# The high and low activation tensors begin 64 and 32 bytes past a multiple of 128

**Profile.** The page is one execution under the profiler, slowest core; times in us unless marked ns, Lnnn a source line. Parts: engine busy times, 40 slices in busy tenths (PEclk is TensorE's granted clock), DMA queues, the critical chain, the costliest instruction groups (busy, mean ns, idle before and its releaser), DMA issues. The chain is left out here.

```text
span 1919.0 us, 26969 instructions
## 1 busy us (share of the span) xinstructions
PE 1880.6 (98%) x10366; PEld 1583.1 (82%) x10366; DVE 786.4 (41%) x1395; ACT 731.9 (38%) x1201; POOL 959.1 (50%) x552
## 2 busy tenths in 40 slices
PE   7999999999999999999999999999999999999998
PEld 4998888888888878978578888888886988876998
DVE  5666543544344235545744101010146871227223
ACT  4324324422221245455846222222254332458235
POOL 2535653555554445475533555554353444557652
PEclk9999999999999999999999999999999999999999
DMA  9555543566656422225522333333232344321232
GB/s 353 163 169 163 169 157 103 180 183 188 194 177 211 140 88 79 80 89 144 159 69 78 99 96 92 96 99 96 80 97 66 90 104 106 88 83 39 69 105 93
DMA packets 222678, 236.71 MB, mean 123 GB/s; under 512 B 15248, under 2 KB 182968, under 8 KB 222312
## 3 DMA queue, kind: packets, MB, share of 16 engines
q1 hardware_dynamic: 217744, 219.31, 37.6%
q10 hardware_dynamic: 4824, 15.88, 2.5%
HBM read 232.36 MB, written 2.79 MB: 123 GB/s over the span
## 5 line engine op out<-in xcount | busy, mean ns | idle before, releaser
L862 POOL TENSOR_TENSOR w_lo<-raw,w_hi 128x1024 fp32r<-128x1024 f32 (+1 forms) x296 | 722.1, 2452 | 493.7 <-ACT w_hi L855 478.8
L1600 PE MATMUL acc<-hh,w_hi 128*128 128x512 f32 (+1 forms) x1472 | 552.4, 375 | 8.8 <-POOL w_lo L862 4.5
L1600 PE MATMUL acc<-hh,w_lo 128*128 128x512 f32 (+1 forms) x1472 | 546.3, 371 | 0.0
L1600 PE MATMUL acc<-hl,w_hi 128*128 128x512 f32 (+1 forms) x1472 | 546.0, 371 | 0.0
L855 ACT ACTIVATE w_hi<-raw 128x1024 fp32r<-128x1024 f32 (+1 forms) x292 | 304.2, 1052 | 404.2 <-DMA raw<-in_ffn_w_down 156.5
L1600 PEld LDWEIGHTS acc<-hh,w_hi 128*128 128x128 f32 x1472 | 277.4, 188 | 66.6 <-issue 16.6
L1600 PEld LDWEIGHTS acc<-hh,w_lo 128*128 128x128 f32 x1472 | 277.4, 188 | 48.2
L1600 PEld LDWEIGHTS acc<-hl,w_hi 128*128 128x128 f32 x1472 | 277.6, 189 | 46.0 <-issue 0.2
L2190 DVE SCALAR_TENSOR_TENSOR ada_wide<-ada_raw,c_act,ada_wide 128x1024 f32<-128x1024 f32 x84 | 153.6, 1829 | 147.0 <-DMA ada_raw<-in_ada_w 116.8
L1600 PE MATMUL acc<-w_hi,hh 128*128 128x256 f32 x672 | 192.0, 286 | 0.0
L1600 PE MATMUL acc<-w_hi,hl 128*128 128x256 f32 x672 | 190.3, 283 | 0.0
(11 more groups left out here) (564 smaller groups left out, 2816.4 us busy)
## 6 DMA issues: line engine op xcount, KB each, us to landing
raw<-in_ffn_w_gu SPq DMA_DIRECT2D x176, 256.0 KB, 3.2
raw<-in_w_in SPq DMA_DIRECT2D x52, 512.0 KB, 3.6
ada_raw<-in_ada_w SPq DMA_DIRECT2D x50, 512.0 KB, 6.3
raw<-in_ffn_w_down SPq DMA_DIRECT2D x44, 512.0 KB, 3.6
raw<-in_a_w_in SPq DMA_DIRECT2D x32, 512.0 KB, 3.6
ada_raw<-in_ada_w ACTq DMA_DIRECT2D x30, 512.0 KB, 5.3
raw<-in_a_w_out SPq DMA_DIRECT2D x16, 512.0 KB, 3.6
ada_raw<-in_kv_ada_w SPq DMA_DIRECT2D x16, 512.0 KB, 5.4
```

The source lines that it names most:

```text
L862: eng.tensor_tensor(w_lo[:, s, part, :], raw[:, s, part, :], w_hi[:, s, part, :].bitcast(F32), ALU.subtract).then_inc(w_split, 1)
L1600: ins = pe.matmul(out, w, x, start=first and n == 0, stop=last and n == len(pairs) - 1, skip_group_check=check)
```

**Old kernel.**

| | before |
|---|---|
| median of three runs | 1922.01 us |
| profiled execution | 1920.68 us, span 1919.0 us |
| TensorE matmuls busy | 1880.6 us (98%), 10366 matmuls |
| TensorE weight loads busy | 1583.1 us (82%) |
| VectorE busy | 786.4 us (41%) |
| ScalarE busy | 731.9 us (38%) |
| GpSimd busy | 959.1 us (50%) |
| mean granted TensorE clock | 0.997 |

**Reference program.**

```python
def swiglu(h, w_gu, w_down):
    gu = h @ w_gu
    g, u = jnp.split(gu, 2, axis=-1)
    return (jax.nn.silu(g) * u) @ w_down
...
        h = modulate(rms_norm(x, pre_ffn_g[layer]), sh_f, sc_f)
        y = swiglu(h, ffn_w_gu[layer], ffn_w_down[layer])
...
        u = rmsnorm(h, norm_in[i])
        proj = u @ w_in[i]
...
        h = h + jnp.concatenate([hm, ha], axis=-1) @ w_out[i]
        h = h + (p[i] @ w_ple[i]) * jax.nn.sigmoid(h @ w_ple_gate[i])
```

**Modification.**

`hh` and `mix_hi` begin 64 bytes past a multiple of 128, `hl`, `act_lo` and `mix_lo` 32 bytes past one; `act_hi` stays. Two raw staging buffers and the small `pt_hi` and `pt_lo` move by 128 bytes to make room, and what follows `hl` moves by 256 bytes, so their places within 128 bytes are as before. No instruction is added, taken away or reordered.

```diff
--- before.py
+++ after.py
@@ -150,8 +150,9 @@
         w_hi = place("w_hi", [P, RING, KU, COLS], F32R)
         x_tok = place("x_tok", [P, NB, D])
         h_at = cursor[0]
-        hh = place("hh", [P, DC, T], F32R)
-        hl = place("hl", [P, DC, T], F32R)
+        hh = place("hh", [P, DC, T], F32R, at=h_at + 64)
+        hl = place("hl", [P, DC, T], F32R, at=h_at + 16 * K + 160)
+        cursor[0] = h_at + 32 * K + 256
         ident = place("ident", [P, P])
         tri = place("tri", [P, P])
         tri_t = place("tri_t", [P, P])
@@ -202,8 +203,8 @@
         assert room >= 99 * K, room
 
 
-        ada_raw = place("ada_raw", [P, 2, ADA_WIDE], at=ph + 88 * K)
-        sel_raw = place("sel_raw", [P, MH, P], at=ph + 96 * K)
+        ada_raw = place("ada_raw", [P, 2, ADA_WIDE], at=ph + 88 * K + P)
+        sel_raw = place("sel_raw", [P, MH, P], at=ph + 96 * K + P)
         gate_parts = place("gate_parts", [P, T], F32R, at=ph + 97 * K)
 
         u = place("u", [P, GC, T], at=ph)
@@ -223,7 +224,7 @@
         c_row = place("c_row", [DC, P], at=ph + 81 * K + K // 2)
 
         act_hi = place("act_hi", [P, FC, T], F32R, at=ph)
-        act_lo = place("act_lo", [P, FC, T], F32R, at=ph + 44 * K)
+        act_lo = place("act_lo", [P, FC, T], F32R, at=ph + 44 * K + 32)
         xs_down = place("xs_down", [P, NB, D], at=ph + 16 * K)
 
         k_fox = place("k_fox", [P, DC, T], at=ph)
@@ -279,10 +280,10 @@
             "wide": place("dsa_wide", [P, NB, P], at=ph + 8 * K),
             "gate": az, "mask": dmask,
         }
-        mix_hi = place("mix_hi", [P, 12, T], F32R, at=ph)
-        mix_lo = place("mix_lo", [P, 12, T], F32R, at=ph + 50 * K)
-        pt_hi = place("pt_hi", [P, 2, T], F32R, at=ph + 24 * K)
-        pt_lo = place("pt_lo", [P, 2, T], F32R, at=ph + 28 * K)
+        mix_hi = place("mix_hi", [P, 12, T], F32R, at=ph + 64)
+        mix_lo = place("mix_lo", [P, 12, T], F32R, at=ph + 50 * K + 32)
+        pt_hi = place("pt_hi", [P, 2, T], F32R, at=ph + 24 * K + P)
+        pt_lo = place("pt_lo", [P, 2, T], F32R, at=ph + 28 * K + P)
         row_u = place("row_u", [AH, UROW], at=ph + 92 * K)
         one_hot = place("one_hot", [REL_BUCKETS, UROW], at=ph + 44 * K)
```

**Forecast.** TensorE was taken to bound the kernel, busy 1880.6 of 1919.0 us. 1922 us plus nothing, less a little for the open term of addresses in the 13 ns, gave 1919 us, range 1886 to 1932.

**After the run.** Change in run time: +0.53%.

The changed kernel takes 1931.73 us (median of five runs, 1930.27 to 1933.81) against 1922.01 (1920.7 to 1923.58): 9.7 us slower. The quotient of the two medians is 1.0051; the ratio on record is 1.0053, with a 95% interval of 1.004 to 1.0066. The profiled execution's span grew from 1919.0 to 1930.0 us.

The account below looks back on a forecast made before the run.

Parts of the forecast that it names:

- some 8000 products at stake: Products reading a moved tensor: about 3650 of 512 columns, 2000 + 770 of 256, some 1650 down and mixing; 1 ns each is 8 us.
- the likeliest sum is nothing, less a little: Attention product (379 to 381 ns) and VectorE's xpad reads (750 to 752 ns) show no phase effect: 1922 us, slightly less.
- touches 17 stretches instead of 16: 2048-byte rows in 3650 wide products, 2 ns each, as much in half the rest: near 1933 us; slower overall given 0.20.
- 3 of the 13 ns go: Of 13 ns each product costs beyond its columns, ending load-read collisions saves 3: 8000 products, 24 us, to 1898 us.

**Why the prediction was wrong.**

The forecast was 1919 us, leaning to faster; the kernel became 0.5% slower, 1931.73 us. The time lies inside the range of 1886 to 1932, but only just, and on the other side of no change.

The main cause: the pace at which TensorE can follow one large product with the next depends on how far apart, within 256 bytes, the tensor that streams and the tensor being loaded for the next product begin. Before, all the large operands began at the same place within 256 bytes. The change moved most of the activations away from the weights: the high part of the normalised activations by 64 bytes, their low part by 160, the low part of the gated feed-forward by 32. Wide products, 512 columns, lost by it: those that stream the normalised activations went from 227.2 to 230.5 ns a step, +12.1 us over 3624, and the down projections from 227.1 to 233.3, +6.5 us over 1039. Narrow ones, 256 columns, gained: -7.3 us in all. The sum, 11.3 us, accounts for the growth of the span, 11.0.

That it is the distance and not the address is shown by four runs. With every tensor 64 bytes later the kernel took 1921.96 us against 1922.28, all steps unchanged. With the weight ring and the normalised activations both 64 later, their wide steps stayed at 227 ns (1923.69 us against 1921.7, the rest of it from the down, output and mixing products, whose distance to the ring had changed). With the high part at the same byte as in that run, but the ring where it was before, the wide steps that stream the high part took 230.7 ns instead of 227.5. With the activations 128 bytes further from the ring the wide steps were 232.6 ns (1936.92 us against 1922.41), and 232.7 when both stood elsewhere at that same distance.

The ring is also what ScalarE, GpSimd and the DMAs write, so the distance could have mattered through a collision with them. The traces speak against it. In the wide steps during which VectorE, ScalarE and GpSimd did nothing, the mean was 226.8 ns before (379 steps), 230.4 in the changed kernel (397) and 232.6 with the activations 128 bytes further (406). With less than one DMA packet in flight on top of that, it was 226.7, 230.4 and 232.5. The loss is there in full while the other engines are idle and the DMAs nearly so.

Point by point:

- "The change can act only through TensorE's pace, with some 8000 products at stake, one nanosecond each for 0.4%." Right. About 8200 products changed pace, idle time before the largest group stayed at 3 us, and the 11.3 us are all in the steps.
- "An attention product with its rows at many offsets, and VectorE's reads begun 4 to 12 bytes into a row, show no cost or gain of phase, so the likeliest sum is nothing, less a little." This is the step that failed. Those rows could not speak for the case; in its place the runs showed +18.6 us in the wide steps and -7.3 us in the narrow ones, 11.3 us in all. VectorE's read has no load of a next operand beside it. The attention product has one, and its rows do lie at distances of 0 to 60 bytes within 256 from what is loaded, but it multiplies fp32 and not fp32r operands and takes 217 ns a step for 257 columns, nearly twice the 120 of the products at stake for 256. Its step is 216 or 217 ns nearly throughout in all traces: that product shows no effect of the distance, and why it does not is open. The prediction named the other data type and drew the conclusion all the same. None of the large fp32r products of the kernel before stood at a second distance.
- "A row that begins off a multiple of 128 touches 17 stretches instead of 16; at 2 ns a product the time ends near 1933 us." The number is close by luck, and the mechanism false. Begun 64 bytes past a multiple of 128 by every tensor, the kernel is not slower at all.
- "If a load and a moving read collide at equal phases, 3 of the 13 ns go." Equal places do cost the narrow products something: with the high part 64 and the low part 192 bytes from the ring within 256, the step fell from 120.2 to 113.9 ns, 13.3 us in sum. It is false for the wide ones, which at that placement rose to 230.5. Of the placements tried, equal starts were the best for 512 columns and not for 256. The range counted one sign for both widths.
- The low part of the gated feed-forward, moved alone by 32 bytes beside a high part that stayed, cost 4.6 us in the median and 6.5 in the steps. The prediction gave it no term of its own. The longest step, 239 ns, was the one in which that tensor is loaded; the two beside it, whose own pairs begin equally, rose as well, to 233 and 228.

The Trainium skill, in "TensorE: Matmul & The Clock Gate", section "Wait — 56ns, not 53.3ns?", gives the warm step as the columns over 2.4 GHz plus about 2.5 ns. The traces here do not agree: at a granted clock of 1.00 the step is the columns plus 13.9 ns for 512 (227.2 against 213.3) and plus 13.5 for 256 (120.2 against 106.7), and placement alone moved the excess down to 7.2 ns for 256 columns (high and low part 64 and 192 bytes from the ring) and up to 20.0 for 512 (233.3 against 213.3, the down projections of the changed kernel). The Trainium skill, in "SBUF — State Buffer", section "SBUF: two separate sides", says that of the engines' ports only the pair shared by VectorE and GpSimd is contended and that TensorE waits on nobody. As to other engines the traces agree: in the changed kernel the wide steps are 230.4 ns with VectorE, ScalarE and GpSimd idle and 230.5 over all. On TensorE's two reads of its own it says nothing, and it is their distance that moves the step here.

What stays open: why the distance acts, and by what rule. The runs show that it acts, not which part of the memory or of the engine is behind it. Placement does not determine a step entirely either: the same operands at the same places can take different steps, as the last section tells. Only distances of 0, 32, 64, 128, 160 and 192 bytes were tried, and not each with both widths.

**What to carry to other kernels.**

Where fp32r matmuls run back to back, each with a fresh load, the relative start of the streamed and the loaded tensor within 256 bytes is a parameter worth up to some 6 ns of a 227 ns step and 6 ns of a 120 ns step; it is judged against the partner's address, and shifting everything together is no test of it. Judge it by width: the placement that was best for 512 columns (equal starts) was not best for 256 (high and low part 64 and 192 bytes from the ring), so sum the steps by form before choosing one address for a tensor that serves both. Before reading a null effect from a row of the trace, ask whether that row has the partner and the spare time of the product in question.

**What the runs showed of the hardware that was not expected.**

- A shift by 128 bytes is not neutral: 1936.92 us against 1922.41. A shift by 256 of the operands that follow, with the ring in place, was: down steps 227.1 ns and mixing steps 121.1 against 227.1 and 121.0.
- Off the equal start the steps form cycles. In the changed kernel the wide ones repeat every nine products, as in 229, 229, 231, 229, 237, 232, 231, 226, 229 ns; with equal starts nine in ten are 226 to 228.
- The step has a memory. Two runs had the ring 64 bytes later, and in both the operands of the down projections and of the last input product stood at the same addresses; the normalised activations stood 128 bytes from the ring in one and at its own place within 256 in the other. Yet the three down steps had medians of 232, 226 and 229 ns in one and 229, 229 and 231 in the other, with the same mean of 229.0, and the last input product took 117.9 ns a step in one and 113.3 in the other. A few wide products of squares, whose two operands moved together by 256 bytes, stand between those of the normalised activations; their step went from 228.0 to 234.8 ns (24 steps) when only the neighbours' distance had changed. In the run with the high and low part 64 and 192 bytes from the ring, narrow steps go at 113 or 114 ns; where products of another kind break the row, the next few, mostly five to nine, take 114 to 122 ns, and then it is 113 again.
